# Ten gathered rows moved from the one-hot stretch to attention and the query projection

## The edit

Two rows of each batch leave the one-hot stretch, ten in all. Six are done in attention (heads 0 to 5 take three rows in place of two), four in the query projection (pieces 130, 134, 138 and 142 take three in place of two). The order of the rows and their number stay.

```diff
-ATTEND_ROWS = (2, 2, 2, 2, 2, 2, 2, 0)
+ATTEND_ROWS = (3, 3, 3, 3, 3, 3, 2, 0)
...
 HOT_BATCH = (4, 4, 4, 4, 0, 0)
-HOT_ROWS = (1, 1, 1, 1, 2, 2)
+HOT_ROWS = (1, 1, 1, 1, 1, 1)
...
     for n in range(OUT_B, AHEAD - 1):
-        ROWS_AT[n] = 0 if n == QUERY_B - 1 else 1 if n == QUERY_B - 2 or n % 4 == 3 and n < QUERY_B else 2
+        ROWS_AT[n] = 0 if n == QUERY_B - 1 else 1 if n == QUERY_B - 2 or n % 4 == 3 and n < QUERY_B else \
+            3 if n > QUERY_B and n % 4 == 2 else 2
```

## The computation

```python
def peer_ffn(h, w_query, sub_keys, expert_u, expert_v):
    q = rms_norm((hf @ w_query).reshape(t, PEER_HEADS, 2 * PEER_KEY_DIM))
    ...
    v1, i1 = lax.top_k(s1, PEER_TOPK)
    v2, i2 = lax.top_k(s2, PEER_TOPK)
    ...
    top_score, top_pos = lax.top_k(cand_score, PEER_TOPK)
    expert_idx = jnp.take_along_axis(cand_idx, top_pos, axis=-1)
    gate = jax.nn.softmax(top_score, axis=-1)
    ...
        u_sel = jnp.take(expert_u, idx, axis=0)
        act = gelu(jnp.einsum('tkd,td->tk', u_sel, hb)) * gb
        v_sel = jnp.take(expert_v, idx, axis=0)
        return jnp.einsum('tk,tkd->td', act, v_sel)
```

## Where the time went without the edit

| what | value |
|---|---|
| median of 3 runs (lowest, highest) | 2983.47 us (2969.54, 2986.14) |
| the profiled execution, its span | 2975.43 us, 2973.7 us |
| PE busy | 2803.9 us (94%) |
| VectorE (DVE) busy | 2233.4 us (75%) |
| ScalarE (ACT), GpSimd (POOL) busy | 1181.3 us (40%), 1533.8 us (52%) |
| chain of waits, by engine | PE 69%, DVE 11%, DMA 11%, ACT 5% |
| `rows` dot product on DVE (line 1328), one | 2.29 us |
| weighted sum on DVE (line 1341), one | 2.35 us |

### Profiler output for the unedited kernel

How to read it: one execution, slowest core, us unless ns; L and a number is a source line. 1 busy time by engine, 2 the same in 40 slices (tenths; PEclk the granted TensorE clock), 3 DMA queues, 4 the chain that set the end, 5 groups by cost and what they waited for, 6 DMA issues and landing times.

```text
span 2973.7 us, 43212 instructions
## 1 busy us (share of the span) xinstructions
PE 2803.9 (94%) x17757; PEld 2643.4 (89%) x17757; DVE 2233.4 (75%) x3157; ACT 1181.3 (40%) x1387; POOL 1533.8 (52%) x664
## 2 busy tenths in 40 slices
PE   7899899988999989989999899999999999999998
PEld 6677788866879989989999899999999999999997
DVE  6756576766677789979997577777777777778786
ACT  6755532357323333333433333434333333333321
POOL 0000154222242367863334488888867777766662
PEclk9999999989999999999999899999999999999999
DMA  9737638863797868877789899999999999999995
GB/s 362 277 142 263 232 128 328 335 255 127 301 355 279 341 247 297 298 276 298 309 304 371 333 371 353 379 366 383 376 360 407 411 411 388 393 384 382 364 371 217
DMA packets 189485, 949.46 MB, mean 319 GB/s; under 512 B 18352, under 2 KB 77792, under 8 KB 79552
## 3 DMA queue, kind: packets, MB, share of 16 engines
q1 hardware_dynamic: 116704, 485.55, 43.5%
q0 software_dynamic: 60848, 440.59, 38.0%
q10 hardware_dynamic: 11808, 21.70, 1.9%
HBM read 906.46 MB, written 41.22 MB: 319 GB/s over the span
## 4 chain that ended last, share of the span: by engine, by line
PE 69%; DVE 11%; DMA 11%; ACT 5%; POOL 2%; issue 1%; SPq 1%; ACTq 0%; DVEq 0%
PE ps L1686 14%; PE ps L2034 8%; PE ps L2036 8%; PE ps L2035 8%; PE ps L1967 7%; PE ps L1965 6%; PE ps L1966 6%; PE ps L1950 4%; DVE ring_lo L1099 4%; PE ps L1673 4%; DMA ring_raw<-peer_v 3%; POOL ring_lo L617 2%; DVE ps L1341 2%; ACT ring_hi L689 2%; DVE hot_a L1535 2%
## 5 line engine op out<-in xcount | busy, mean ns | idle before, releaser
L617 POOL TENSOR_TENSOR ring_lo<-ring_raw,ring_hi 128x2048 fp32r<-128x2048 f32 x215 | 1000.1, 4652 | 701.5 <-ACT ring_hi L689 699.9
L689 ACT ACTIVATE ring_hi<-ring_raw 128x2048 fp32r<-128x2048 f32 x400 | 762.0, 1918 | 688.2 <-DMA ring_raw<-peer_u 222.8
L1965 PE MATMUL ps<-bT_hi,ring_hi 128*128 128x304 f32 x2048 | 629.3, 307 | 33.0 <-DVE ring_lo L1099 24.8
L2034 PE MATMUL ps<-a_hi,ring_hi 128*128 128x304 f32 x2048 | 629.3, 307 | 31.2 <-DVE ring_lo L1099 15.8
L2036 PE MATMUL ps<-a_hi,ring_lo 128*128 128x304 f32 x2048 | 624.7, 305 | 0.0
L1967 PE MATMUL ps<-bT_hi,ring_lo 128*128 128x304 f32 x2048 | 624.2, 305 | 0.0
L1966 PE MATMUL ps<-bT_lo,ring_hi 128*128 128x304 f32 x2048 | 623.3, 304 | 0.0
L2035 PE MATMUL ps<-a_lo,ring_hi 128*128 128x304 f32 x2048 | 621.8, 304 | 0.0
L1099 DVE TENSOR_TENSOR ring_lo<-ring_raw,ring_hi 128x2048 fp32r<-128x2048 f32 x185 | 452.6, 2462 | 174.9 <-ACT ring_hi L689 174.7
L1965 PEld LDWEIGHTS ps<-bT_hi,ring_hi 128*128 128x128 f32 x2048 | 392.5, 192 | 35.3 <-issue 30.2
L2034 PEld LDWEIGHTS ps<-a_hi,ring_hi 128*128 128x128 f32 x2048 | 390.8, 191 | 36.8 <-issue 27.2
(11 more groups left out here) (310 smaller groups left out, 3772.3 us busy)
## 6 DMA issues: line engine op xcount, KB each, us to landing
ring_raw<-peer_u SPq DMA_DIRECT2D x128, 1024.0 KB, 7.6
ring_raw<-peer_v SPq DMA_DIRECT2D x128, 1024.0 KB, 8.0
ring_raw<-w_in SPq DMA_DIRECT2D x80, 1024.0 KB, 5.4
ring_raw<-w_out SPq DMA_DIRECT2D x32, 1024.0 KB, 4.8
ring_raw<-w_query SPq DMA_DIRECT2D x32, 1024.0 KB, 6.5
g_pair<-gates_scratch SPq DMA_DIRECT2D x64, 320.0 KB, 8.8
gelu_scratch<-ahead ACTq DMA_DIRECT2D x72, 152.0 KB, 5.3
g_in<-gelu_scratch SPq DMA_DIRECT2D x72, 152.0 KB, 7.5
```

Source lines behind the costliest of these rows:

```text
L617: pool.tensor_tensor(ring_lo[s][:], ring_raw[s][:], ring_hi[s][:].bitcast(F32), ALU.subtract)\
L689: act.activation(ring_hi[place(n)][:], ring_raw[place(n)][:], ACT.Copy).then_inc(hi_ok[SLOT[n]], 1)
L1965: pe.matmul(dst, hi[:, e], bT_hi[:, k, 0:NEAR], start=(k == 0), stop=False)
L2034: pe.matmul(dst, hi[:, col], a_hi[:, par, e, :], start=(e == 0), stop=False)
```

## A guess before measuring

It took VectorE as the one-hot stretch's limit, then PE, and ScalarE and VectorE alternating in attention. From 2983 us: -27 one-hot, +29 attention, +5 query projection, +2 clock gives 2992 us, range 2973 to 3012.

## Measured

Slower: a run takes 1.1% more time than it did.

The changed kernel takes 3016.97 us (median of 4 runs, 3008.50 to 3020.62), the kernel before 2984.73 us (2969.54 to 2986.14): ratio 1.0113, 95% interval 1.009 to 1.0136. It is slower by about 1.1%, 5 us above the top of the forecast range.

What follows compares the result with a forecast made beforehand.

Steps and rivals of the forecast that it cites:

- Attention, forecast +29 us: Attention stage: a third row per head waits about 5.2 us for its buffer's reload; the stage grows by about 29 us.
- Query projection, forecast +5 us: Query projection: three of four added rows hide behind PE, the one at the last piece with rows does not; 5 us allowed.
- The forecast 2 us for a lower clock: Whole kernel: 2 us allowed for a lower clock while PE waits longer in attention.
- One-hot stretch, forecast -27 us: One-hot batches: VectorE falls to about 51 us, PE then limits at 55.5; 5.5 us less per batch, 27 in all.
- For the last batch: Last one-hot batch: gains nearly as much as the others, because two gathers fewer also relieve the DMA engines.
- a failure of the query projection: Query projection: rows also delay weight-piece residuals, 2.3 us and a wait each, about 3006 us; slower by over 0.5%: 0.33.

## Review

### Why the prediction was wrong

The changed kernel takes 3017 us, where 2992 us was forecast. The main cause of the outcome: the attention stage grew by 28.7 us, and little came back for it. Its six added rows wait for a buffer, and the ten rows taken from the one-hot stretch had stood where VectorE would otherwise wait for PE, so that stretch fell by 0.9 us where 27 us was forecast.

- **Attention, forecast +29 us, measured +28.7 us: right, mechanism and size.** The forecast was that a third row for a head has to wait until one of two buffers is filled again, 5.2 us a head; the trace after shows waits of up to 5.5 us and 31.2 us in all. With 13 us of work on six rows, and less the 15 us by which VectorE's waits for ScalarE fell (23.7 to 8.3 us), that is the 29 us that the forecast had, term by term. With the attention rows alone the kernel took 3013.4 us against 2983.0. With a third buffer and the same rows VectorE's waits for rows fell to 0.9 us, the stage came within 4 us of the one before, and the kernel took 2989.5 us against 2979.2. One thing was seen too narrowly: the wait hangs on the pace of the two buffers too, and not only on the place of the third row. With that row moved later in the head, half of the wait stayed (16.1 us), most of it before the next head's second row.

- **Query projection, forecast +5 us, measured +4.3 us in that stage: right in size and in place, but it hardly reaches the total.** The forecast was that only the rows at the last piece can't be hidden, and PE's wait at the end of the stage did grow, from 5.7 to 9.6 us. With the four query rows alone the kernel took 2981.9 us against 2983.0, ratio 1.001 (0.9991 to 1.003), as the output projection ahead of it was about 3 us shorter. The forecast 2 us for a lower clock can't be separated; the measured 28.7 us of attention hold them.

- **One-hot stretch, forecast -27 us, measured -0.9 us: this is the step that failed.** It said that VectorE was the limit of a batch of six weight pieces (61 us), that it would need 51 us once two rows had left, and that PE would then limit it at 55.5 us. The sum of 51 us was right (51.5 measured), and the period stayed at 61 us. The error was to compare sums of busy time over a batch, as if work could be moved freely within it. The batch is a loop with a fixed order: beside the four pieces with one-hots VectorE sets the pace (a row, a residual and four groups of one-hots, 10.97 us each, against 10.2 us of PE), and at its end PE waits 4.5 us for the last residual; then PE works through two pieces without needing VectorE, which can't run ahead, as its one-hot buffers are a ring of three. Rows beside those two pieces, and these were the ones that left, are free. Before, VectorE was filled up there for 13.7 us by rows and a wait for a gather; after, for 11.2 us by fewer rows and a wait of 6.4 us for PE, and the 2.5 us between them went in three more waits for PE.

  Taking two rows of each batch out of the pieces with one-hots instead, and leaving the others alone, made a batch 55.1 us long, the stretch 24 us shorter, and the kernel 2991.9 us against 2983.0 (the changed kernel: 3017.0 against 2984.7). So the forecast gain, 5.5 us a batch, was there to be had, but not from the rows that this change moved.

  For the last batch the forecast counted on fewer gathers at its end. Behind the last one-hot product the changed kernel did gain 4.7 us up to the first down product, and so did the others in which all five batches had lost two rows; that is all that the ten rows gave back.

- **The range, 2973 to 3012 us,** had room for a failure of the query projection (about 3006 us, the one way to the slow side that was named); a failure of the one-hot term, 27 us, was not in it. 2992 us plus the missing 26 us is 3018 us, 1 us from the measured median. That it comes so near is partly luck: the 4.7 us behind the stretch and the 3 us of the output projection aren't in this sum, nor are the 7.4 us by which the down products were longer in the profiled execution.

The Trainium skill's page "SBUF — State Buffer", section "Who interferes with whom", says that a VectorE instruction with two SBUF inputs contends with a GpSimd instruction that reads SBUF. The traces agree, and it bears on the loop: the last residual of a batch, which PE waits for, takes 4.9 to 5.1 us on VectorE while GpSimd makes one of its own, and 2.28 us elsewhere. In the kernel whose batches took 55.1 us every residual on VectorE took 2.28 us, so part of its gain can be this; no run separates it from the two rows.

### What to carry to other kernels

Before work is moved off the "busy" engine of a periodic stretch, write the period down as a chain with its handovers and see which pieces of work lie between two of them where the engine then waits; a sum of busy times over the period tells only a lower bound. For gathers into buffers, the pace is at most the number of buffers divided by (landing plus use): with two buffers, 7.4 us and 2.3 us, three rows need 14.5 us (an estimate), more than the 11.8 us that a head took before. Here a third buffer took the wait away, and one other place for the row only half of it. When the donor and the receiver of moved work are judged apart, the range should hold the case that one of them gives nothing.

### What the runs showed of the hardware that was not expected

An indirect gather's issue on GpSimd takes 0.94 us or 2.75 us: in attention the first one behind a used row, issued while VectorE's next row runs, is the long one (651.26 us, 2.75 us), and the next, issued past its end, the short one (654.31 us, 0.94 us). In the one-hot stretch before it is the same beside the residual, a VectorE subtraction of two SBUF inputs: 2.73 us at 1405.96, against 0.94 us at 1457.43 beside the one-hots. Each of these long issues ends 0.8 us after the VectorE instruction that it runs beside. The 1.8 us come back at the landing: it is 7.3 to 7.4 us behind the start of a long issue (651.26, 669.51 us), and 5.4 to 5.6 us behind that of a short one that doesn't follow another at once (661.28, 679.46 us). So they are part of each wait of 5.4 to 5.5 us for a third row. Why the issue is held was not tested.

PE's granted clock was lower where it paused: one pause of 4.5 us a batch goes with 0.94 over the stretch, and without them it is 0.98. In the kernel before, PE's matmuls follow one another every 0.25 us behind the pause that ends at 1443.58 us, until 1448.48, and every 0.14 us from then on: the lower and the higher level of the granted clock. Of the 24 us gained by taking rows from beside the pieces with one-hots, 9 us are PE's own busy time.
